# Layer norms with a square root on ScalarE and a reciprocal on VectorE

**Profile.** One profiled execution on the slowest core, in us unless ns is written; L12 is line 12 of the kernel. 1 busy time (PEld: TensorE's weight loads), 2 busy tenths in 40 slices (PEclk: granted clock), 3 DMA queues, 4 the chain that ended last, 5 costly groups with the idle time before them and its releaser, 6 DMA issues.

```text
span 1767.4 us, 35274 instructions
## 1 busy us (share of the span) xinstructions
PE 1592.3 (90%) x13896; PEld 1518.2 (86%) x13896; DVE 893.5 (51%) x1355; ACT 678.4 (38%) x1059; POOL 452.4 (26%) x479
## 2 busy tenths in 40 slices
PE   7999999997679879999899999999865987999994
PEld 7999999885478879999799999898844976999994
DVE  4444346734753664444464444574357355644444
ACT  4333334541643343333343333445325424433332
POOL 5222713032150232221052211300424213322111
PEclk9999999997688989999999999999866988999997
DMA  7454435431300335544355544364303004455430
GB/s 201 143 154 143 150 113 144 121 110 48 78 3 3 99 108 151 146 154 144 107 148 148 149 144 154 76 168 118 109 0 79 4 3 122 143 146 151 147 115 30
DMA packets 292837, 197.70 MB, mean 112 GB/s; under 512 B 7494, under 2 KB 265914, under 8 KB 292736
## 3 DMA queue, kind: packets, MB, share of 16 engines
q1 hardware_dynamic: 286752, 180.90, 35.1%
q0 software_dynamic: 5984, 15.36, 3.6%
HBM read 187.46 MB, written 8.78 MB: 111 GB/s over the span
## 4 chain that ended last, share of the span: by engine, by line
PE 79%; DVE 7%; ACT 5%; issue 3%; POOL 2%; POOLq 2%; DMA 2%; DVEq 1%; ACTq 0%; SPq 0%
PE bank L1682 22%; PE bank L1683 22%; PE bank L1684 22%; DMA out_s_n<-scratch 1%; PE bank L748 1%; PE bank L553 1%; PE bank L660 1%; POOLq L2121 1%; PE bank L744 1%; DVE z L2028 1%; PE bank L1753 1%; ACT scratch L949 1%; DVE x L2030 1%; PE bank L557 1%; PE bank L467 1%
## 5 line engine op out<-in xcount | busy, mean ns | idle before, releaser
L1997 DVE TENSOR_TENSOR wlo<-raw,whi 128x1024 fp32r<-128x1024 f32 x340 | 429.4, 1265 | 478.2 <-ACT whi L1869 477.7
L1682 PE MATMUL bank<-xh,whi 128*128 128x320 f32 x2016 | 632.6, 314 | 30.2 <-POOL xl L2130 24.9
L1683 PE MATMUL bank<-xl,whi 128*128 128x320 f32 x2016 | 629.3, 312 | 0.0
L1684 PE MATMUL bank<-xh,wlo 128*128 128x320 f32 x2016 | 629.0, 312 | 0.0
L1869 ACT ACTIVATE whi<-raw 128x1024 fp32r<-128x1024 f32 x340 | 359.6, 1059 | 566.6 <-PE bank L1684 561.8
L1682 PEld LDWEIGHTS bank<-xh,whi 128*128 128x128 f32 x2016 | 384.7, 191 | 35.8 <-issue 32.2
L1683 PEld LDWEIGHTS bank<-xl,whi 128*128 128x128 f32 x2016 | 384.5, 191 | 0.0
L1684 PEld LDWEIGHTS bank<-xh,wlo 128*128 128x128 f32 x2016 | 384.1, 191 | 0.0
L2110 POOL TENSOR_TENSOR hl<-scratch,hh 128x320 f32 x88 | 145.2, 1651 | 436.4 <-DVE scratch L2048 436.4
L1682 PE MATMUL bank<-hh,whi 128*128 (+1 forms) x704 | 218.6, 310 | 0.7 <-ACT vec L1905 0.7
L1684 PE MATMUL bank<-hh,wlo 128*128 (+1 forms) x704 | 217.4, 309 | 0.0
(11 more groups left out here) (366 smaller groups left out, 1717.9 us busy)
## 6 DMA issues: line engine op xcount, KB each, us to landing
raw<-in_ffn_wg SPq DMA_DIRECT2D x88, 512.0 KB, 3.8
raw<-in_ffn_wu SPq DMA_DIRECT2D x88, 512.0 KB, 3.8
raw<-in_ffn_wd SPq DMA_DIRECT2D x88, 512.0 KB, 3.7
raw<-in_w_in SPq DMA_DIRECT2D x60, 512.0 KB, 3.8
raw<-in_w_out SPq DMA_DIRECT2D x16, 512.0 KB, 4.3
spare<-in_state_C POOLq DMA_DIRECT2D x2, 2048.0 KB, 11.1
out_s_C<-spare POOLq DMA_DIRECT2D x2, 2048.0 KB, 11.7
scratch<-in_state_wkv POOLq DMA_DIRECT2D x2, 1024.0 KB, 15.2
```

Source lines behind the costliest of these rows:

```text
L1682: pe.matmul(out, w_hi, hi, start=start, stop=False)
L1683: pe.matmul(out, w_hi, lo, start=False, stop=False)
L1684: return pe.matmul(out, w_lo, hi, start=False, stop=stop)
L1997: dve.tensor_tensor(wlo[:, slot, :], raw[:, slot, :], whi[:, slot, :].bitcast(F32), ALU.subtract).then_inc(lo_ready.sem, 1)
```

**Timings so far.**

| what | value |
|---|---|
| time, median of 3 runs (lowest, highest) | 1772.07 us (1764.69, 1773.31) |
| profiled execution: its time, its span | 1769.09 us, 1767.4 us |
| mean granted TensorE clock, as a share of full speed | 0.926 |
| TensorE matmul busy | 1592.3 us (90%) |
| VectorE busy | 893.5 us (51%) |
| ScalarE busy | 678.4 us (38%) |
| layer norms in a launch | 6 |
| table loads at L1878 / L1882 | 6 / 6, 1283 ns each |

**Task.**

```python
def _layer_norm(x, g, b):
    xf = x.astype(jnp.float32)
    mu = xf.mean(-1, keepdims=True)
    var = jnp.mean(jnp.square(xf - mu), -1, keepdims=True)
    return ((xf - mu) * lax.rsqrt(var + LN_EPS)).astype(x.dtype) * g + b
...
def _layer(x, st, w):
    x = _layer_norm(ALPHA * x + 0.5 * _swiglu(x, w['ffn1_wg'], w['ffn1_wu'], w['ffn1_wd']), w['ln1_g'], w['ln1_b'])
    p = x @ w['w_in']
    ...
    x = _layer_norm(ALPHA * x + mix, w['ln2_g'], w['ln2_b'])
    x = _layer_norm(ALPHA * x + 0.5 * _swiglu(x, w['ffn2_wg'], w['ffn2_wu'], w['ffn2_wd']), w['ln3_g'], w['ln3_b'])
```

**Patch.** The early one-element activation and the activation of the variance take the square root in place of the logarithm. The exponential with its drain goes. VectorE inverts the root in place once it has waited for it, drains, and scales as before.

```diff
@@ ScalarE, layer_norm @@
-                    act.activation(early, sq[0:1, 0, 0:1], ACT.Ln)
+                    act.activation(early, sq[0:1, 0, 0:1], ACT.Sqrt)
                     act.wait_ge(var_ready.sem, var_ready.by(L, which + 1))
-                    act.activation(rstd, var, ACT.Ln)
-                    act.drain()
-                    act.activation(rstd, rstd, ACT.Exp, scale=-0.5).then_inc(rstd_ready.sem, 1)
+                    act.activation(rstd, var, ACT.Sqrt).then_inc(rstd_ready.sem, 1)
@@ VectorE, layer_norm @@
                     dve.wait_ge(rstd_ready.sem, rstd_ready.by(L, which + 1))
+                    dve.reciprocal(rstd, rstd)
+                    dve.drain()
                     g0 = V_LN + which * 2 * KT
```

**Forecast.** The prediction took the chain from variance to VectorE's first scaling, six times a launch, as the bound. A 1.9 us reciprocal and a drain, less the winnable 0.95 us, meant 1.1 us later each: +6.5 us, 1778.6 us, range 1772 to 1787.

**After the run.** Change in run time: +0.59%.

The changed kernel took 1781.08 us, the median of 20 runs (1772.0 to 1787.77), against 1771.88 us (1763.39 to 1778.24, 20 runs) for the kernel before. The ratio is 1.0059, with a 95% interval of 1.0044 to 1.0075: slower by 8 to 13 us. The profiled execution took 1778.28 us with a span of 1776.6 us, 9.2 us more than the span before.

A forecast was written before the change was run, and what follows sets the result against it.

The forecast's parts named there:

- TensorE has nothing to multiply until the first normalized tile arrives: At a layer norm, TensorE's first matmul of the next stage waits on the chain from variance to VectorE's first scaling.
- VectorE's mean subtraction holds back what ScalarE saves, and at most 0.95 us can be won: At a layer norm, root ready about 259.65 us, but VectorE subtracts the mean until 260.52 us; only 0.95 us idle winnable.
- The reciprocal takes 1.6 to 2.2 us, 1.9 us taken: On VectorE's path before the first scaling, 320 elements a row, extended from 16 elements at 4.5 to 6.3 ns each.
- Nothing later makes up for a shift: After the first scaling VectorE paces the eight tiles, so a shift stays, six times a launch; 1.1 us later each.
- The early table load stays, off the path: On ScalarE, the second table load of 1.28 us goes, while the early one remains without delaying the path.
- TensorE's clock may add or give a microsecond or two: As TensorE's waits grow, its clock may move the kernel's time a microsecond or two either way.
- Rival: a long reciprocal costs as little as a scaling, 0.49 us: Growth in tiny reciprocals is start-up cost; first scaling 0.3 us earlier at six norms, kernel ending at 1770 us.

**Why the prediction was right, and where it was off.**

The forecast was 1778.6 us, 6.5 us slower, with 1772 to 1787 us as the range. Measured were 1781.08 us against 1771.88 us before, and a ratio of 1.0059 [1.0044, 1.0075]. So the direction and the range held. Of the three cases it was the one with a chance of 0.34, slower by over 0.5%, that came, narrowly, and not the one with 0.6, within 0.5%.

The main cause of the outcome is the reciprocal of 320 elements a row on VectorE. It takes 2.15 us and stands wholly on the path to the first scaling of a tile at each of six layer norms, and only 0.87 us of what ScalarE saves there can be set against it. From VectorE's mean to that first scaling each norm took 4.38 us before and 5.73 us after (once 5.91 us), 8.3 us in all. With three reciprocals in a row this stretch became 10.2 us and the kernel took 1805.27 us; with the reciprocal added and logarithm and exponential kept it became 6.6 us and the kernel took 1784.39 us.

- *TensorE has nothing to multiply until the first normalized tile arrives.* Not so at the first norm of each layer, where 44 small matmuls of the mixers follow the sums. In the changed kernel they ended 1.7 and 3.4 us before the first matmul on the new tile, so the step cost the forecast nothing.
- *VectorE's mean subtraction holds back what ScalarE saves, and at most 0.95 us can be won.* Right. The root was ready 0.9 us before the subtraction ended, and with the reciprocal left out and the root taken of a constant 1 the scaling came 0.87 us earlier than in the kernel before. Of the 1.8 us that a table load and an exponential had taken, less than half reached the path.
- *The reciprocal takes 1.6 to 2.2 us, 1.9 us taken.* Right as a range and low as a point. It took 2.15 us. Of the two slopes, 6.3 ns an element (from 4 and 16 elements) was the one that held to 320; the 4.5 ns of the last two lengths did not. This is the term that was mis-sized; with it 1.1 us a norm became 1.35 us, and 6.5 us became 8.3 us.
- *Nothing later makes up for a shift.* Borne out for the change. TensorE's first matmul came 2.68 us after the first scaling before and after. The three feed-forward stretches between norms took 243.5 to 244.6 us before and after. That every shift of the path reaches the time one for one is not borne out: without the reciprocal and with a constant 1 under the root, the stretches from mean to first scaling were 5.2 us shorter in all and the kernel took the same time (ratios 1.0006 [0.9991, 1.0021] and 0.9998 [0.9980, 1.0016]).
- *The early table load stays, off the path.* Only four of the six did: there was none at the second norm of a layer, behind a root of the mixers. They lay off the path, so nothing came of it.
- *TensorE's clock may add or give a microsecond or two.* In the profiled execution the norms give 8.3 us of 9.2 us, which leaves 0.9 us; the ratio over all runs makes the whole 10.5 us (7.8 to 13.3). At one feed-forward block ScalarE's wait for the first matmuls ended 15.35 us after the first scaling instead of 14.70 us, with the granted clock low for longer; in the others it moved by 0.15 us at most. The mixers' stretches moved by +2.3 and -2.0 us. The mean granted clock was 0.9216 in 20 runs of the changed kernel and 0.9264 in 36 of the kernel before. The size is in line, but the interval of the ratio is too wide to show it.
- *Rival: a long reciprocal costs as little as a scaling, 0.49 us.* Refuted by 2.15 us. Even with no reciprocal at all the kernel was not faster.

What remains open is why the kernel without the reciprocal gained nothing, though its norms were shorter. The constant in it is not the reason: the kernel before, with a constant 1 in its norms as well, took 0.9990 [0.9971, 1.0010] of its time. One norm of the six shows a cause: at the first norm of the second layer the 44 small matmuls took 7.36 us at a granted clock of 0.67, instead of 5.09 us at 1.00, and ended after the first normalized tile was ready. So from the mean to TensorE's first matmul on that tile it took 7.19 us instead of 7.06 us, and the 0.87 us were lost there. For the rest, its runs had a lower mean granted clock (0.9231 against 0.9264), which by the spread of the kernel before's own runs is worth about 4 us, an estimate that doesn't hold for the kernel with three reciprocals. What makes the clock lower there was not found. The same may have added a little to the change itself; that is not shown.

The Trainium skill, "ScalarE: Activation LUTs", section "What it computes", advises for an inverse root VectorE's reciprocal followed by a square root on ScalarE, as ScalarE's own function for it has accuracy issues. Here that pair, in the other order, cost more time than the logarithm and exponential that it replaced. The same page's section "Table sets: the hidden batching unit" says that one set holds both logarithm and exponential, so that the pair needs one load. This case's trace differs: a load of 1283 ns stands between them at all six norms of the kernel before.

**What to carry to other kernels.**

Before work moves from one engine to another, look at what the receiving engine does at that moment: ScalarE's 1.8 us were worth 0.87 us up to the first scaling because VectorE was busy beside them, and VectorE's 2.15 us were worth all of themselves. A reciprocal of a long row costs several times a multiplication of the same shape (2.15 against 0.49 us at 128x320). Its price came out by the slope over the widest span of lengths in the trace (6.3 ns an element from 4 to 16), and not by that of the two longest (4.5 ns from 12 to 16). And a chain shortened by less than 1 us may give nothing in the whole: see what other work the next engine still has at that moment, as TensorE's 44 small matmuls here, and weigh it by timed runs, not by the chain.

**What the runs showed of the hardware.**

- A reciprocal on VectorE grows by 6.3 ns an element from 16 to 320 elements and repeats to a nanosecond or two: 2152 to 2154 ns at all layer norms.
- The time of the kernel before spreads over 1763 to 1780 us from run to run, and the spread goes with the granted clock: over 36 of its runs the span grew by 0.33 us with each microsecond at 1.2 GHz. The kernel with three reciprocals doesn't follow that slope.
- At six layer norms the first scaling came 0.87 us earlier, and the time stayed where it was in 22 timed runs, with a mean granted clock of 0.9231 instead of 0.9264.
- The same 44 small matmuls of 8x8 at one place of the kernel took 5.09 us at a granted clock of 1.00 and 7.36 us at 0.67.
- Where logarithm and exponential follow each other, a table load of 1283 ns stood between them each time, six times in a launch.
